# Mixers: the attention's steps grouped behind the third pair of each doubling phase

**Profile.** The page is one execution under the profiler, slowest core; times in us unless marked ns, Lnnn a source line. Parts: engine busy times, 40 slices in busy tenths (PEclk is TensorE's granted clock), DMA queues, the critical chain, the costliest instruction groups (busy, mean ns, idle before and its releaser), DMA issues. The chain is left out here.

```text
span 3156.1 us, 52460 instructions
## 1 busy us (share of the span) xinstructions
PE 2991.1 (95%) x18304; PEld 2472.4 (78%) x18305; DVE 2328.7 (74%) x3596; ACT 1731.9 (55%) x2186; POOL 56.8 (2%) x61
## 2 busy tenths in 40 slices
PE   7999898999999999989889988799999999999999
PEld 3688546998888999977759976688888888888887
DVE  3665863789788666666645566698998999998998
ACT  3444402335533444446324464378888888888886
POOL 0000000000000000000000000000000000000000
PEclk9999899999999999999889998899999999999999
DMA  7562052444687666643135331399999999999995
GB/s 268 209 230 77 20 227 63 148 155 167 251 264 238 206 213 208 213 133 125 55 137 190 120 126 37 111 412 412 383 373 375 372 384 364 378 385 363 387 370 217
DMA packets 228409, 739.01 MB, mean 234 GB/s; under 512 B 23783, under 2 KB 60056, under 8 KB 225432
## 3 DMA queue, kind: packets, MB, share of 16 engines
q1 hardware_dynamic: 222936, 705.01, 60.7%
q0 software_dynamic: 4160, 27.79, 2.9%
q10 hardware_dynamic: 1152, 4.19, 0.3%
HBM read 707.55 MB, written 29.36 MB: 233 GB/s over the span
## 5 line engine op out<-in xcount | busy, mean ns | idle before, releaser
L3872 DVE TENSOR_TENSOR moe_lo<-moe_raw,moe_hi 128x1024 fp32r<-128x1024 f32 x756 | 887.5, 1221 | 66.6 <-ACT moe_hi L3699 47.6
L3699 ACT ACTIVATE moe_hi<-moe_raw 128x1024 fp32r<-128x1024 f32 x756 | 791.5, 1062 | 154.9 <-PE moe_pB L3632 88.1
L3632 PE MATMUL moe_pB<-moe_hi,moe_hEh 128*128 128x512 f32 x1008 | 399.2, 396 | 0.3 <-DVE moe_hEl L3937 0.3
L3632 PE MATMUL moe_pB<-moe_hi,moe_hEl 128*128 128x512 f32 x1008 | 393.1, 390 | 0.0
L3632 PE MATMUL moe_pB<-moe_lo,moe_hEh 128*128 128x512 f32 x1008 | 392.7, 390 | 0.0
L3632 PEld LDWEIGHTS moe_pB<-moe_hi,moe_hEl 128*128 128x128 f32 x1008 | 189.3, 188 | 41.0
L3632 PEld LDWEIGHTS moe_pB<-moe_hi,moe_hEh 128*128 128x128 f32 x1008 | 189.3, 188 | 39.3 <-issue 1.7
L3632 PEld LDWEIGHTS moe_pB<-moe_lo,moe_hEh 128*128 128x128 f32 x1008 | 189.5, 188 | 37.7
L3650 PE MATMUL moe_pB<-moe_hi,moe_ah 128*128 128x512 f32 x504 | 197.1, 391 | 5.6 <-DVE moe_al L3881 5.6
L1941 PE MATMUL exp_pO<-exp_vh,exp_ah 128*128 128x512 f32 x512 | 200.1, 391 | 1.7 <-DVE exp_al L2026 1.7
L1941 PE MATMUL exp_pO<-exp_vl,exp_ah 128*128 128x512 f32 x512 | 200.0, 391 | 0.0
(11 more groups left out here) (812 smaller groups left out, 6643.5 us busy)
## 6 DMA issues: line engine op xcount, KB each, us to landing
moe_raw<-in_moe_w SPq DMA_DIRECT2D x758, 512.0 KB, 6.8
value_ring<-in_peer_v SPq DMA_DIRECT2D x128, 512.0 KB, 4.3
key_ring<-in_peer_u SPq DMA_DIRECT2D x64, 512.0 KB, 3.6
exp_us<-in_peer_u SPq DMA_DIRECT2D x64, 512.0 KB, 5.7
inp_w<-in_w_mod SPq DMA_DIRECT2D x48, 512.0 KB, 6.1
inp_w<-in_w_tiles SPq DMA_DIRECT2D x40, 512.0 KB, 5.8
gates<-route_big POOLq DMA_DIRECT2D x8, 2048.0 KB, 7.7
exp_gs<-gates SPq DMA_DIRECT2D x32, 512.0 KB, 5.6
```

What stands on the lines that cost most here:

```text
L3632: i = pe.matmul(pB[:, kind], l[:, kd], m[:, n % HALVES, ns], start=kd == 0 and x == 0, stop=kd == KD - 1 and x == 2)
L3699: act.activation(hi[:, n % HALVES], raw[:, n % RING], ACT.Copy).then_inc(hi_ready, 1)
L3872: dve.tensor_tensor(lo[:, n % HALVES], raw[:, n % RING], hi[:, n % HALVES], ALU.subtract).then_inc(lo_ready, 1)
```

**Starting point.**

| | us |
|---|---|
| median of 3 runs | 3165.51 |
| lowest, highest | 3157.82, 3165.54 |
| profiled execution, own time | 3157.82 |
| profiled execution, span | 3156.1 |
| TensorE busy over the span | 2991.1 (95%) |
| VectorE busy over the span | 2328.7 (74%) |
| ScalarE busy over the span | 1731.9 (55%) |

**Computes.**

```python
def step(state, inp):                      # the recurrence, token by token
    r_t, w_t, k_t, v_t, kk_t, a_t = inp
    sa = jnp.einsum('bhvk,bhk->bhv', state, -kk_t)
    state = (state * w_t[:, :, None, :]
             + sa[..., None] * (kk_t * a_t)[:, :, None, :]
             + v_t[..., None] * k_t[:, :, None, :])
    return state, jnp.einsum('bhvk,bhk->bhv', state, r_t)
...
q = rms_norm(q, q_head_g)                  # the attention
k = rms_norm(k, k_head_g)
...                                        # rotary embedding on the last 32 of 96
s = jnp.einsum('bhqd,bhkd->bhqk', q_blk, k).astype(jnp.float32) * scale
s = jnp.where(key_chunk[None, :] <= q_chunk[:, None], s, -jnp.inf)
p = jax.nn.softmax(s, axis=-1).astype(v.dtype)
return jnp.einsum('bhqk,bhkd->bhqd', p, v)
...
sv = jnp.einsum('gts,bnsgc->bntgc', w, vb) + jnp.transpose(b_s)[None, None, :, :, None]
y = u * sv.reshape(B_, S_, C_WIDTH)        # the gated spatial mixer
return rms_norm(y, out_g)
```

**Change tried.** Both `fill` and `empty` take `at_once` steps of the generator behind every pair whose number is the last of a group of `at_once`, where they took one behind each pair. `at_once` is 1 up to the phase W0 and AT = 3 from there on, so that three steps stand behind the third pair of each phase M0, T0, W1 and so on. The order of the steps among themselves stays, and so does the phase that each belongs to.

```diff
@@ fill, on TensorE
                         i.then_inc(q["bank_psum"], 1)
-                        next(attend, None)
+                        for _ in range(at_once if p % at_once == at_once - 1 else 0):
+                            next(attend, None)
-                attend = iter(())
+                attend, at_once = iter(()), 1
                 fill("AB", "AT", "BT")
...
                     if n == 0:
-                        attend = side()
+                        attend, at_once = side(), AT
@@ empty, on VectorE
                         evict(phase, dst, p, mask, add)
-                        next(attend, None)
+                        for _ in range(at_once if p % at_once == at_once - 1 else 0):
+                            next(attend, None)
...
-                attend = iter(())
+                attend, at_once = iter(()), 1
                 empty("AB", "Tm", mask=LV1)
...
                     empty(f"W{n}", "W", mask=4 + n)
+                    at_once = AT
                     if n < LEVELS - 1:
```

**Predicted.** TensorE was taken to bound the doublings; -1.3 + 0.7 + 0.2 = -0.4 us a layer, about -1 us in all, perhaps 1 to 2 us more from the clock; 3162 us, mostly from a new median nearer the middle, range 3153 to 3168 us.

**Effect.** Change in run time: -0.4%.

| | us |
|---|---|
| before, median of 7 runs | 3162.02 (3156.07 to 3165.54) |
| after, median of 7 runs | 3148.28 (3144.94 to 3152.13) |
| ratio | 0.996, 95% interval 0.9947 to 0.9972 |
| after, profiled execution: own time, span | 3148.28, 3146.5 |

The kernel became faster by 13.7 us by the medians, 9 to 17 us by the interval. The spans of the two profiled executions differ by 9.6 us (3156.1 - 3146.5), and the stages of the mixers hold all of it.

What follows compares the result with a forecast made beforehand.

Steps and rivals of the forecast that it cites:

- TensorE bounds the doublings, and only its waits can be won: Both layers' doublings: TensorE is the bound, no work is removed, only its waits of some 3 to 6 us a layer can move.
- The clock may come back earlier and give 1 to 2 us: TensorE's clock may rise earlier with the change, giving another 1 to 2 us beyond the new order's gain.
- Two fills ahead of the transposes save 1.3 us a layer: First transposes of queries and keys: two fills ahead fill the 1.69 us wait for VectorE's rotation, saving about 1.3 us a layer.
- The wait for the gated output's normalisation grows by 0.7 us: Transposes of the gated output: VectorE's normalisation comes behind more work, so the 0.83 us wait grows by about 0.7 us.
- A run of three transposes with two banks, each copied by ScalarE, adds 0.2 us: Grouped transposes: three in a row with two banks, each copied by ScalarE, add perhaps 0.2 us a layer.
- Steady phases do not change: Steady part of the doublings: a phase repeats every 3.34 us, VectorE keeps up when its steps are grouped, nothing is gained.
- The case in which TensorE waits for VectorE in every phase: Grouped steps in about nine phases: 0.6 us waiting each in both layers, 11 us on top, 3174 us.
- Nothing behind the doublings: From phase Q to the end of the stage: the prediction gave no term for this stretch.
- A new median falls nearer the middle, so 3162 us: Whole program: earlier times spread from 3157.82 to 3165.54 us, median at the upper end; a new median nearer the middle gives 3162 us.

**Why the prediction was wrong: the clock's share was forecast too small.**

Predicted were 3162 us (3153 to 3168) and no measurable change: about 1 us from the new order, 1 to 2 us more from the clock. Measured were 3148.28 us against 3162.02 before, ratio 0.996 (0.9947 to 0.9972). The step that failed is that the change could win nothing but TensorE's waits, with the clock as a small extra.

**Main cause.** The gain lies where queries and keys are transposed, at the start of the doublings, between the second fill of the phase W0 and the first of W1: that stretch fell from 18.91 and 16.14 us in the two layers to 14.65 and 13.15 us, 7.25 of the 10.48 us that the two stages of the mixers lost in the profiled executions. The larger part of it, about 4.2 us, is TensorE's clock. Just ahead, TensorE waits again and again for VectorE to empty the banks of the phases before W0 (KA, RB and RK), for 1 to 2.8 us at a time, and the granted clock falls to half (1.2 GHz; the 5 us from 1515 us on read 0.50). With the steps grouped, the three fills of M0 come before the transposes and fill their wait of 1.69 us: slow fills now run where TensorE stood waiting (1.3 us), and full clock (2.4 GHz) is back sooner, in the first layer some 6 us earlier (worth 2.8 us over both layers). The granted clock of the stretch rose from 0.58 and 0.70 to 0.69 and 0.78. The order itself gave about 3.1 us. With TensorE kept at full clock by spare matmuls the same regrouping was worth 1.35 us a layer; with TensorE's steps grouped in the phases M0 and T0 alone and VectorE untouched, the stretch was 29.28 us in both layers together instead of 35.05; with grouping from W1 on alone it was 36.19 us.

That the waits cost the clock is shown: spare matmuls in them kept it at 1.00. What in the new order brings it back sooner, the filled wait or the fills standing in a row, no run separates. In the first layer of the kernel before, TensorE was busy without a gap for 9.5 us from the first transposes on, all of it at half clock, before full clock came back; in the second layer full clock was back after some 3 us. So where it returns within one order is partly luck, and the 4.2 us carry that luck.

The Trainium skill, page "TensorE: Matmul & The Clock Gate", section "What's actually happening", says that half clock is the default and that activity releases the throttle. The trace agrees where the waits were filled with spare matmuls: the granted clock read 1.00 in both layers, against 0.58 and 0.70.

Point by point:

- *TensorE bounds the doublings, and only its waits can be won* (3 to 6 us a layer). The first half held. The second was the faulty step: at half clock the busy time is itself stretched, so more than the waits was on offer. The windows of before had a granted clock of 0.85 and 0.88 in them, and the timeline had the same fill at 1.12 and at 0.68 us.
- *The clock may come back earlier and give 1 to 2 us.* Right in mechanism, too small in size: about 4.2 us. The trace of the kernel before could have priced it: the gated mixer's product alone took 3.51 us at half clock in the first layer and 2.06 us in the second, where full clock came back while it ran.
- *Two fills ahead of the transposes save 1.3 us a layer.* The wait went from 1.69 to 0.28 us, as forecast. But fills left alone between transposes also cost more: a fill between two of them takes 0.61 us from start to start, three in a row take 1.55 us. The order as a whole gave about 1.55 us a layer in this stretch, where the forecast had 1.1 (1.3 less the 0.2 below).
- *The wait for the gated output's normalisation grows by 0.7 us.* It grew by 0.31 us, to 1.14, and grouping still won 0.29 us a layer over all phases from W1 on, where the forecast had a loss of 0.7.
- *A run of three transposes with two banks, each copied by ScalarE, adds 0.2 us.* Right: 0.25 us.
- *Steady phases do not change.* Right: 3.34 us a phase before and 3.35 after. The case in which TensorE waits for VectorE in every phase did not come up. (Its 11 us on top of 3162 give 3173 us, not 3174.)
- *Nothing behind the doublings.* This was not looked at. From the first fill behind the doublings (phase Q) to the end of the stage the kernel after was 2.66 us shorter in the two layers, all of it in the first. With the load of the output weights issued about 12 us later, that stretch took 24.65 and 24.91 us in the order before and 24.65 and 24.66 in the order after, against 28.31 and 27.47 and 25.55 and 27.57 with the early load. So it is the load that costs 1 to 4 us a layer there, partly in waits inside fills with no semaphore behind them. The 2.66 us are hardly the new order's doing: in the two kernels with spare matmuls, both with the early load, the stretch took 54.70 us in the order before and 54.19 in the order after, with waits of 1.8, 1.65, 1.8 and 1.95 us inside the fills of both. That these are waits for instructions is argued, not shown; a packet of the instruction queue runs in the 2 us window in which the wait of 2.53 us begins, none in the next.
- *A new median falls nearer the middle, so 3162 us.* It did: 3162.02 us, but for the kernel before. The forecast thereby rested on the kernel before alone and gave the change almost nothing.

What stays open: the medians differ by 13.7 us and the profiled stages by 10.5. The profiled execution of the kernel before was a quick one, 4.2 us below its median (3157.82 us), that of the kernel after stood at its median, so about 4 us of the gain by the medians are not in these two traces. Grouping in M0 and T0 alone was timed 3.5 to 13 us faster and grouping from W1 on alone 5 to 14.5 us faster, while their profiles show 6.7 and 2.65 us less in the stages of the mixers. The second timed gain is not explained; the runs of the kernel before beside them drifted by some 8 us.

**What to carry to other kernels.**

Where TensorE's granted clock is under 1 in a stretch, price every TensorE row there at both levels before you call the stretch full: independent work moved up into a wait was paid twice here, once as filled wait (about 3.1 us with the rest of the order) and once as half clock that cost less (about 4.2 us). When two instruction streams are interleaved by a counter, look first at the place where one stream waits for a producer, not at the steady rhythm. And look past the stretch that was changed, to a large load that starts at its end.

**What the hardware showed that was not expected.**

- Beside a load of twice 2048 KB TensorE stood still for 2.53 and 1.18 us inside fills that wait for no semaphore, and the first of these waits was followed by windows at 0.65 and 0.50 granted clock. With the load about 12 us later both waits were gone from there.
- The granted clock's return is not tied to the program: between the second fill of W0 and the first of W1, the same order of TensorE's work took 18.91, 20.16 and 20.15 us in the first layer of three kernels that don't differ there, and the grouped order 13.15, 14.89 and 14.76 us in the second.
- TensorE busy 9.50 of 9.50 us read a granted clock of 0.50 throughout, from the first transposes on in the first layer of the kernel before.
- 64x64 fills cost more when they alternate with 128-wide matmuls: 0.61 us each from start to start against 1.55 us for three in a row, at full clock.
